# Hybrid encoder layer on eight cores: cross attention's scores set among the query rows, memory norm cut into three parts

### Which function is being tuned?

```python
for l in range(DEPTH):                       # DEPTH = 1
    n1 = rmsnorm(h, g_mix[l])
    q, k, v, u, gates = split(n1 @ w_in[l])
    a = gqa_block_attention(rope(rmsnorm(q)), rope(rmsnorm(k)), v) @ w_attn_up[l]
    p = (pool_map(multiscale_pool(u)) * pool_scale[l]) @ w_pool_up[l]
    g_a, g_p = split(sigmoid(gates + b_gate[l]))
    h = h + (g_a * a + g_p * p) @ w_out[l]

    # cross attention: 4 heads of 256, 256 memory tokens
    n2 = rmsnorm(h, g_cross[l])
    mn = rmsnorm(mem, g_mem[l])
    xq = (n2 @ w_xq[l]).reshape(b, s, 4, 256)
    xk, xv = split(mn @ w_xkv[l])
    sc = einsum('bshd,bmhd->bhsm', xq, xk) * 256 ** -0.5
    pr = softmax(sc)
    xo = einsum('bhsm,bmhd->bshd', pr, xv)
    h = h + xo @ w_xo[l]

    h = h + square(relu(rmsnorm(h, g_ffn[l]) @ w_ff1[l])) @ w_ff2[l]
return rmsnorm(h, g_final)                   # (16, 2048, 1024)
```

### Which lines change?

Three things change. The CROSS string has another order: scores of head 0 come between query rows 2, 3 and 4 and not after row 3, the first half of head 2's scores comes before row 6, the second stays behind the values of head 0, and the products with the values and the output rows of the later heads are interleaved otherwise. Lower-case p puts the copy of a product on VectorE, which was on ScalarE for all; it is used once, for the last product. (Lower-case t, the other engine for the copy of the transposes, is not used.) The memory norm of the first sequence, which was issued in one piece after the startup, is now issued within it in its three parts: squares (m0), sum and reciprocal root (m1), scaling (m2), with `u` rows and one slice of self attention between.

```diff
         STARTUP = (...
-                   "c2 r6 u2 u1 a1 s7 u1 r7 a1 M0 u2 wc k3 v3 c3 u1 u1 a1 u2 wm wb a1 u1")
+                   "c2 r6 u2 u1 a1 s7 u1 r7 a1 M0 u2 wc k3 v3 c3 m0 u1 u1 m1 a1 u2 wm m2 wb a1 u1")
...
-                      M=lambda i: mem_load(0))
+                      M=lambda i: mem_load(0), m=mem_norm)
...
-        def mem_norm():
-            sq256(xs[:], XSK, 4)
-            stat256(mbank(), 0, 4)
-            apply256(xs[:], XSK, C_GMEM, 0, lambda kc: (mn[:, kc, :], mnk(kc)))
+        def mem_norm(part=None):
+            if part in (None, 0):
+                sq256(xs[:], XSK, 4)
+            if part in (None, 1):
+                stat256(mbank(), 0, 4)
+            if part in (None, 2):
+                apply256(xs[:], XSK, C_GMEM, 0, lambda kc: (mn[:, kc, :], mnk(kc)))
...
-        CROSS = ("Q0 Q1 Q2 Q3 S00 S01 Q4 Q5 N00 N01 S10 S11 T0 Q6 Q7 N10 N11 P00 P01 S20 S21 T1 S30 S31 N20 N21 "
-                 "P10 T2 P11 N30 N31 O04 P20 O14 P21 T3 O26 P30 P31 O16 O06")
+        CROSS = ("Q0 Q1 Q2 S00 Q3 S01 N00 Q4 Q5 N01 S10 S11 T0 S20 Q6 N10 Q7 N11 P01 P00 "
+                 "S21 T1 S30 S31 N20 N21 P10 T2 N30 P11 N31 P21 O04 P20 T3 O14 O26 P30 p31 O06 O16")
...
-                copy("act" if xh % 2 else "dve", U[:, 2 * xh:2 * xh + 2, :]...
+                copy("act" if xh % 2 != other else "dve", U[:, 2 * xh:2 * xh + 2, :]...
...
-            def x_pv(xh, dc):
+            def x_pv(xh, dc, eng):
...
-                copy("act", U[:, k, :], ps[:, b, :], [PS(b)], [("U", k)])
+                copy(eng, U[:, k, :], ps[:, b, :], [PS(b)], [("U", k)])
...
-                elif t[0] == "P":
-                    x_pv(int(a[0]), int(a[1]))
+                elif t[0] in "Pp":
+                    x_pv(int(a[0]), int(a[1]), "act" if t[0] == "P" else "dve")
...
         set_bg(at0, 2)
-        mem_norm()
         mem_stage()
```

More of the change, by code:

```diff
@@ L940, in x_scores, with x_trans @@
                 norms[xh, hp] = norm
-            def x_trans(xh):
+            def x_trans(xh, other=False):
                 pn, pk = PNS[xh % 2]
@@ L949, in x_trans @@
                         tr(pb[:, c0:c0 + 128], pn[:, t4, mt * 128:(mt + 1) * 128], [(pk, t4 // 2)], [PS(b)])
-                copy("act" if xh % 2 else "dve", U[:, 2 * xh:2 * xh + 2, :].rearrange("p a n -> p (a n)"), pb,
+                copy("act" if xh % 2 != other else "dve", U[:, 2 * xh:2 * xh + 2, :].rearrange("p a n -> p (a n)"), pb,
                      [PS(b)], [("U", 2 * xh), ("U", 2 * xh + 1)])
-            def x_pv(xh, dc):
+            def x_pv(xh, dc, eng):
                 b = mbank()
@@ L979, in x_step @@
                     norms[int(a[0]), int(a[1])]()
-                elif t[0] == "T":
-                    x_trans(int(a))
-                elif t[0] == "P":
-                    x_pv(int(a[0]), int(a[1]))
+                elif t[0] in "Tt":
+                    x_trans(int(a), t[0] == "t")
+                elif t[0] in "Pp":
+                    x_pv(int(a[0]), int(a[1]), "act" if t[0] == "P" else "dve")
                 elif t[0] == "O":
```

### What does the profiler show before the change?

How to read it: one execution, slowest core, us unless ns; L and a number is a source line. 1 busy time by engine, 2 the same in 40 slices (tenths; PEclk the granted TensorE clock), 3 DMA queues, 4 the chain that set the end, 5 groups by cost and what they waited for, 6 DMA issues and landing times.

```text
span 2441.3 us, 36913 instructions; the slowest of 8 cores (2419.1 to 2441.3 us)
## 1 busy us (share of the span) xinstructions
PE 2234.1 (92%) x11542; PEld 948.0 (39%) x11768; DVE 1421.2 (58%) x1928; ACT 1332.2 (55%) x1959; POOL 609.7 (25%) x478
## 2 busy tenths in 40 slices
PE   5888899979998899989899999998899999999997
PEld 2333333334333343344433444334433344334443
DVE  5743466646665567745467646675467646773513
ACT  5585465545555465555345556555565556555521
POOL 3302134131231223211342031322123131321131
PEclk9999999989999999999999999999999999999999
DMA  8656999852334423264525432334323352325332
GB/s 213 117 147 117 216 215 209 219 173 103 105 112 148 164 105 127 107 186 151 170 107 121 130 139 95 113 110 159 139 104 112 128 183 87 119 98 203 117 142 101
DMA packets 51165, 342.25 MB, mean 140 GB/s; under 512 B 5920, under 2 KB 6048, under 8 KB 17568
## 3 DMA queue, kind: packets, MB, share of 16 engines
q1 hardware_dynamic: 44064, 295.23, 34.3%
q0 software_dynamic: 6912, 44.65, 12.0%
HBM read 338.36 MB, written 46.14 MB: 158 GB/s over the span
## 4 chain that ended last, share of the span: by engine, by line
PE 75%; DMA 8%; DVE 6%; issue 5%; ACT 5%; POOL 1%; DVEq 0%; SPq 0%; ACTq 0%; POOLq 0%; another core or an unknown queue 0%
PE ps L274 74%; DMA cs<-rope 2%; ACT Fm L288 2%; DMA wbuf<-wst 2%; DMA xs<-xH 2%; DVE h L294 1%; DMA outB<-h 1%; ACT PT L288 1%; DVE n L294 1%; DMA wsc<-wbuf 1%; DVE PN L298 1%; DVE h L291 1%; DVE xst L923 1%; POOL U L291 0%; PE ps L278 0%
## 5 line engine op out<-in xcount | busy, mean ns | idle before, releaser
L274 PE MATMUL ps<-n,wbuf 128*128 128x512 bf16 x3515 | 831.5, 382 | 46.2 <-ACT Fm L288 18.4
L274 PE MATMUL ps<-U,wbuf 128*128 128x512 bf16 (+1 forms) x3374 | 783.8, 378 | 22.6 <-POOL U L291 7.6
L288 ACT ACTIVATE PT<-ps 128x1024 bf16<-128x1024 f32 (+1 forms) x536 | 509.1, 1000 | 259.4 <-PE ps L274 225.0
L291 DVE TENSOR_TENSOR Fb<-Fb,PT 128x1024 f32<-128x1024 f32 x427 | 581.0, 1361 | 59.4 <-ACT PT L288 29.0
L274 PEld LDWEIGHTS ps<-n,wbuf 128*128 128x128 bf16 x3616 | 342.0, 98 | 493.1 <-issue 119.3
L274 PEld LDWEIGHTS ps<-U,wbuf 128*128 128x128 bf16 x3456 | 327.7, 98 | 446.8 <-issue 96.0
L291 POOL TENSOR_TENSOR U<-Fm 128x512 bf16<-128x512 f32 x192 | 240.3, 1252 | 748.1 <-ACT Fm L288 317.4
L298 DVE TENSOR_SCALAR Fm<-ps 128x512 f32<-128x512 f32 x128 | 88.4, 690 | 203.3 <-PE ps L274 203.3
L291 DVE TENSOR_TENSOR Fm<-ps,Fm 128x512 f32<-128x512 f32 x128 | 85.8, 687 | 164.6 <-PE ps L274 154.0
L291 POOL TENSOR_TENSOR U<-h 128x512 bf16<-128x512 f32 x64 | 76.7, 1200 | 360.9 <-PE ps L274 257.2
L291 POOL TENSOR_TENSOR h<-h,Fm 128x512 f32<-128x512 f32 x64 | 120.8, 1887 | 181.9 <-DVE Fm L291 181.9
(11 more groups left out here) (129 smaller groups left out, 1741.5 us busy)
## 6 DMA issues: line engine op xcount, KB each, us to landing
wbuf<-wsc SPq DMA_DIRECT2D x154, 1024.0 KB, 5.1
wbuf<-wsc SPq DMA_DIRECT2D x56, 768.0 KB, 4.9
wbuf<-wst POOLq DMA_DIRECT2D x33, 1024.0 KB, 16.1
wsc<-wbuf SPq DMA_DIRECT2D x22, 1024.0 KB, 16.5
h<-xB SPq DMA_DIRECT2D x16, 1024.0 KB, 7.5
outB<-h SPq DMA_DIRECT2D x16, 1024.0 KB, 4.4
xs<-xH SPq DMA_DIRECT2D x10, 1024.0 KB, 8.6
cs<-rope SPq DMA_DIRECT2D x13, 512.0 KB, 8.0
```

What stands on the lines that cost most here:

```text
L274: S.op("pe", lambda e: e.matmul(out, lhsT=lhsT, rhs=rhs, start=start, stop=stop), reads, writes)
L288: S.op("act", lambda e: e.activation(out=out, in_=in_, func=func, **kw), reads, writes)
L291: S.op(eng, lambda e: e.tensor_tensor(out=out, in0=in0, in1=in1, op=op), reads, writes)
```

### How long did it take before?

| what | value |
|---|---|
| time, median of 3 runs | 2579.55 us (2445.52 to 2612.72) |
| profiled execution, its time | 2442.79 us |
| profiled execution, its span | 2441.3 us (cores 2419.1 to 2441.3) |
| TensorE (PE) busy | 2234.1 us, 92% |
| VectorE (DVE) busy | 1421.2 us, 58% |
| ScalarE (ACT) busy | 1332.2 us, 55% |
| GpSimd (POOL) busy | 609.7 us, 25% |
| chain that ended last | PE 75%, DMA 8%, DVE 6%, issue 5%, ACT 5%, POOL 1% |
| granted clock of the eight cores, mean | 0.978 to 0.985 of 2.4 GHz |

### What was predicted before the run?

TensorE, busy 92% of the span, was taken to bound the kernel; 8 to 16 us from cross attention plus 5 us from the memory norm, 13 to 21 us off 2442.8 us, gave 2425 us, range 2406 to 2446 us.

### Did it help?

New time over old: 0.9928, so faster.

| | before | after |
|---|---|---|
| time, median of 5 runs | 2448.78 us (2445.52 to 2612.72) | 2428.14 us (2425.63 to 2433.57) |
| ratio to before | 1 | 0.9928, 95% interval 0.9910 to 0.9946 |
| span of the profiled execution, slowest core | 2441.3 us | 2424.1 us |
| span, mean of the eight cores | 2431.1 us | 2414.4 us |
| granted clock, mean of the eight cores | 0.982 | 0.984 |

The kernel became 0.7% faster, some 17.6 us. Measured again beside some of the experiments, the ratio was 0.9945 (0.9931 to 0.9959), 13 us.

A forecast was written before the change was run, and what follows sets the result against it.

The forecast's parts named there:

- The copy of head 1's transposes comes 1.2 us earlier: Cross attention, each block: ScalarE's copy stands behind two exponentials instead of four, so it ends 1.2 us earlier.
- Then VectorE's divisions for head 2 limit: Cross attention: head 2's transposes still wait for VectorE's divisions, coming 0.9 to 1.5 us sooner, not 3.
- The product with the values that now stands close behind head 2's transposes: Cross attention: product P21, now close behind T2, may wait 0.4 us for VectorE's copy.
- 1 to 2 us per block: Net gain expected in each block's cross attention; over eight blocks 8 to 16 us.
- The first memory norm gives 6.0 us, 5 us after what weight loads take back: Startup, once: TensorE's 6.0 us of waits at the memory norm hidden among u rows; 5 us remain after weight loads.
- the way to 2465 us: Cross attention: early exponentials delay query-row copies, costing some 3 us more per block than won; over 2% slower, chance 0.02.

### Why was the prediction right?

The kernel became some 17.6 us faster (2428.14 us, ratio 0.9928), and 13 us when measured again (0.9945), where 2425 us had been forecast from 13 to 21 us of gain. The time was right. Of its reasons some held and some were wrong in size, and one effect that decides whether the parts are worth anything was not in it.

**The main cause.** TensorE waits less in and just behind cross attention. (1) The new order of cross attention, with the PSUM banks that it takes in the kernel after, is worth 0.40% (10.0 us by the mean of the cores): with the old memory norm and these banks the ratio was 0.9960. Its waits for ScalarE's copies of transposes fell from 26.6 to 17.3 us, those for VectorE's divisions and reciprocals rose by some 3 to 4, and those for additions to h fell from 4.5 to 1.2. (2) About half to two thirds of this depends on the banks. Cross attention takes them in turn from six, of which self attention's scores use two, and one buffer taken more or less ahead turns the whole rotation. With the same order and the rotation one step further on the ratio was 0.9987, so that 0.27%, 6.6 us (4.6 us by the mean of the cores), hangs on whether output row 2 of cross attention lies in a bank that the next block's self attention needs for its first scores. Of the six blocks behind which self attention starts at once, it did so behind two before and does so behind one now. With the order alone the waits for additions to h went up to 6.8 us. It is the moved memory norm that turns the rotation by that one step. (3) The memory norm in parts gives the rest: 0.9960 became 0.9945 with it. These intervals overlap, but the means of the cores of single executions, 2418.3 to 2421.9 and 2413.9 to 2417.6 us, do not; they are 4.3 us apart on average. Alone, with the banks that it then gets, it gave 0.9999.

**"The copy of head 1's transposes comes 1.2 us earlier, because head 2's first exponentials are done before it."** Right: TensorE's wait ahead of head 1's product fell from 3.16 to 2.19 us in the second block, 1.0 us, and from 26.6 to 17.4 us in all. With head 2's first scores put back in their old place it was 3.21 us again.

**"Then VectorE's divisions for head 2 limit, so not the whole wait is won."** Right, and stronger than forecast. Waits for divisions and the reciprocals ahead of them rose from 2.3 to 6.2 us. With head 2's first scores put back the kernel took only 3 to 4 us more than after, though 8.4 us of wait had returned. With the copy of head 1 moved to VectorE, the wait for it vanished and an equal one of 2.2 us appeared at head 2's transposes, and the kernel took 8 us more (ratio 0.9977).

**"The product with the values that now stands close behind head 2's transposes may wait 0.4 us for VectorE's copy."** A wait of that size is there, 0.51 us in the second block, ended by VectorE's reciprocal, which stands in VectorE's order right behind that copy; over the kernel it is 1.5 us, half of what was set.

**"1 to 2 us per block."** Right as a sum, wrong as an account, and so in part luck. Taken from the last column sum ahead of cross attention to the 200th weight load behind it, the stages of the eight blocks took 322.9 us before and 313.4 after (mean of the cores), 1.2 us less per block. The fall in listed waits for the copy, less the rise for the divisions, is 5.3 us (9.2 less 3.9), 0.7 us per block. The early first half of head 2's scores, from which the forecast had its 1 to 2 us per block, brought 3 to 4 us in all, under 0.5 per block; the rest of the 5.3 came from the other changes of order, for with those scores put back the waits for copies, divisions and reciprocals were together still some 1.6 us below those of the kernel before. What filled the sum up are the 3.3 us of bank waits, which the forecast did not have.

**"The first memory norm gives 6.0 us, 5 us after what weight loads take back."** The 6.0 us went. But the start of the first cross attention came only some 2 to 4 us sooner with that part alone; a wait of 2.1 us until a memory key was copied and 2.6 us more for self attention's output came up. Weight loads took nothing: waits for weights loaded for the first time were 12.5 and 11.3 us. That the part is worth nothing when alone, since it turns the banks the wrong way for the old order, was missed altogether.

**"If scores come early, ScalarE becomes late all through cross attention", the way to 2465 us.** It did not come: between the last column sum and head 1's product TensorE waited for ScalarE nowhere, on no core and in no block, but for the one wait ahead of that product.

**The clock.** In the two profiled executions the mean granted clock of the cores was 0.982 before and 0.984 after, but that is no gain of the change. Over all executions that count it was 0.9826 and 0.9824 before (chips A and B) and 0.9827 and 0.9832 after (in the two measurements), a difference of 0.0001 to 0.0008, under 2 us, while single executions of the kernel before spread from 0.979 to 0.984. What a shorter wait does to the clock is seen behind it. Stretches of the kernel before in the second block, around its 3.16 us wait (columns: stretch, length, busy us and count of PE, PEld, DVE, ACT, POOL, then granted clock, DMA share, GB/s):

```profile
578.00:582.00 4.00, 0.93 (x10) 0.59 (x6) 3.40 (x11) 3.48 (x10) 0.00 (x0) 0.94 0.51 215
582.00:586.00 4.00, 3.63 (x16) 1.86 (x18) 2.36 (x9) 3.33 (x10) 0.00 (x0) 0.63 0.00 0
586.00:590.00 4.00, 3.99 (x25) 1.87 (x25) 0.63 (x2) 2.11 (x3) 0.00 (x0) 1.00 0.02 4
```

and of the kernel after, around its 2.19 us wait:

```profile
565.00:569.00 4.00, 1.94 (x21) 1.44 (x18) 3.36 (x10) 3.37 (x9) 0.00 (x0) 1.00 0.74 262
569.00:573.00 4.00, 2.76 (x17) 1.23 (x18) 2.72 (x11) 3.71 (x11) 0.00 (x0) 1.00 0.00 0
573.00:577.00 4.00, 4.00 (x26) 2.06 (x25) 0.69 (x2) 1.75 (x3) 0.00 (x0) 1.00 0.01 4
```

Behind the longer wait the clock was at its lower level, 1.2 GHz, for most of a stretch (0.63 on average), and 16 matmuls were begun there where 25 were in the next. Behind the shorter one it stayed at 2.4 GHz. The Trainium skill, "TensorE: Matmul & The Clock Gate", section "HAM oscillation — how this bites in real kernels", says that a wait in a loop can make the work behind it start at the low clock each time; this trace agrees for this block. It is no rule of this kernel. Of the 64 blocks of the eight cores, 58 in the kernel before have at least 0.6 us at the low level between 1 us before and 10 us behind the start of head 1's product; in the two profiled executions of the kernel after, 46 and 49 have it behind the 2.2 us wait. Half of the time at the low level is lost; over a core's eight blocks that went from 13.0 us to 12.2 and 12.6, so the clock gave under 1 us. With head 1's copy on VectorE, where the 2.2 us wait stands ahead of head 2's transposes, all 64 show it, and 15.8 us were lost.

What stays open: why the kernel before took some 2447 us in the first measurement and 2440 later, which is all of the difference between 0.9928 and 0.9945; what of the new order belongs to the scores of head 0 among the query rows and what to the later interleaving, which no run tells apart; and what the bank rotation alone would give the kernel before, whose order was never run with other banks than its own and those of the memory norm alone.

### What carries over to other kernels?

When parts of a change do not add up, look for a shared counter. Here buffers are dealt out in rotation, and one call more or less ahead of a loop decides for the whole kernel whether two stages meet in the same bank; compare the bank that each row gets before believing that an order is good. A wait for an engine in a chain with another engine close behind is worth only the distance between the two: here a wait of 3.2 us per block hid one for VectorE, which showed as soon as 1 us of the first was gone.

### What did the runs show of the hardware?

A wait of 3.16 us on TensorE was followed by a stretch with a mean granted clock of 0.63, and 58 of 64 such waits had some time at 1.2 GHz behind them, 1.6 us lost for each on average, so such a wait cost more than its own length. Beyond that nothing unexpected was seen; the bank waits are the kernel's own dependencies.
